# A diffusion backbone block on eight cores: z's projection in three fp32r passes, norm sums and ada tiles moved

## The chip, the cores and the metric

One Trainium2 chip, program on its 8 cores (cores 0 to 3 are one die, 4 to 7 the other). The metric is the device time of the slowest core in microseconds, median of several runs.

## What is computed

Two layers over 1024 latent tokens of width 1024, with 256 context tokens, all in fp32. Cut to what matters here:

```python
def modulate(x, g, shift, scale):
    return rmsnorm(x, g) * (1 + scale) + shift

# layer 0, hybrid_mixer
proj = u @ w_in                       # u = modulate(h, ...)
z, xbc, dt_raw, uv = jnp.split(proj, [o1, o2, o3], axis=-1)
...                                   # convolution of xbc, state-space scan: y
y = y.reshape(bsz, seq_len, SSD_D_INNER) * jax.nn.silu(z)
y_ssd = rmsnorm(y ...)
gate_u, v = jnp.split(jax.nn.gelu(uv), 2, axis=-1)
...                                   # layernorm of v, spatial gating: y_sg
out = jnp.concatenate([y_ssd, y_sg], axis=-1) @ w_out
# each layer: h = h + g1 * mixer; h = h + g2 * (square(relu(u @ w1)) @ w2)
# layer 1: mixer is conformer_conv (u @ w_pw1, depthwise convolution of 31 taps, layernorm, @ w_pw2)
sh1, sc1, g1, sh2, sc2, g2 = jnp.split(silu(c) @ ada_w[i] + ada_b[i], 6, axis=-1)
```

The result is the latent stream after a last rmsnorm.

## The kernel before

Every core owns 128 tokens and computes the first layer's scan for all of them; its own window is WIN = 158 columns (128 and 15 on each side), the whole sequence with halos COLS = 1350 columns in three segments of 450. Activations lie transposed, channels on the partitions, in 8 pieces of 128 (KT = 8). Weights come as units of 1 MB (128 x 2048) through ring slots on SyncE's queue, in the order of UNITS; a unit is loaded when the groups that used its slot are done (UNIT_END, line 437). A "group" is one accumulation in a PSUM bank; PLAN lists all groups in TensorE's order with their banks and with the engine that reads them, and every engine waits on counters of it. Nothing is scheduled at run time: each engine's program is written out by hand, and its queue is in order.

In order of time:
- **Head.** SyncE loads x (8 pieces), then the first ada0 units, few (all small tables, the triangles for the scan's sums at its end) and w_b (lines 422 to 457). ScalarE squares the 8 pieces of x (line 890), VectorE adds three pairs (1268), TensorE sums over channels in five turns of three matmuls (527), ScalarE makes rstd (894, 898). Then, per piece k, VectorE multiplies by rstd (1282), ScalarE applies the modulation (913), VectorE masks (1279) and TensorE runs ada products (507), dt (540) and B (544).
- **X's stage** (line 671). Eight tiles m. project_parts computes X in three fp32r passes over high and low parts: the high part of the weights is a rounded copy by ScalarE (x_weights_high, 1016), the low part a subtraction by VectorE (x_weights_low, 1432). Then turn_x(m - 1), which needs silu(4 + m - 1) (962, 964), which needs VectorE's convolve(4 + m - 1) (1379), and scan(m - 2). In VectorE's queue the ada tiles (modulations, ada_tile, 1234) stand between these: each is a row block of ada_w (0.5 MB, loaded by GpSimd's queue, 481, when the buffer is free; two buffers in this stage, five later), multiplied by silu(c) and summed. MODS_X gives how many stand in each tile m; 80 in all.
- **v** (gating_values, 688): four units in three fp32r passes of 256 columns, split by gating_high (1063) and gating_low (1444) into v_hi and v_lo.
- **z, gu** (gate, line 699, matmul 705): 16 groups of 8 fp32 matmuls of 158 columns with u's window uwin (1438). ScalarE applies silu to z (1122), VectorE multiplies y (1504). After gu's fourth group come the sums of y's squares (719).
- **s, out** (727, 740), then a norm: TensorE sums the squares of the 8 pieces of h (h_sums, 747), ScalarE makes rs (rsqrt, 1114, 1116), VectorE and ScalarE make the pieces of vb (1553, 1150).
- **w1, w2 of layer 0** (761, 772): 32 groups h1, squared by VectorE, with ada tiles after two of three (squares, 1556), then 8 groups h2, which VectorE adds to h (add_to_h, 1547) after two ada tiles each (line 1569) and, ahead of the last, after the bias of all modulations (1571).
- **Layer 1**: pw1 (834), the 31-tap convolution by VectorE and, for three tiles, by TensorE (1607, 841), layernorm, pw2 (862), w1 and w2 with fp32r passes of 512 columns (791, 804), transposes of the result (812), the last norm, the products with the final gain (1668) and eight stores (467).

An fp32 matmul leaves two records in the trace, an fp32r matmul one.

Of the kernel before, what the change touches and what calls it, by code (L numbers as in the profile page):

```python
# [20 lines left out]
F32 = mybir.dt.float32  # L21
# [5 lines left out]
P = 128  # L27
# [71 lines left out]
SQ_SUMS = [("sq_paired", 1, 0), ("sq_paired", 2, 2), ("sq_paired", 3, 0), ("sq_ready", 7, 2), ("sq_ready", 8, 3)]  # L99
# [90 lines left out]
MODS_X = [3, 5, 5, 5, 5, 4, 4, 2]  # L190
ADA_SMALL = sum(MODS_X)
# [48 lines left out]
def build_program():  # L240
# [129 lines left out]
    def high_rows(s, k0, k1):  # L370
# [13 lines left out]
    v_lo = lambda j: by_rows(ring_parts[:, SLOT[UNIT_NO["v", j]], :])  # L384
    otok = csil
# [12 lines left out]
    names = ("tri_loaded c_loaded cin_loaded cst_zero wb_loaded ada_turned par_loaded sg_loaded h_loaded out_stored acs_stored silu_c ada_used sq_ready sq_paired sq_used rstd_ready xr_ready "  # L398
# [3 lines left out]
             "sg_ready hsq_ready vm_ready vb_ready hid_ready c_ready mean_done w_high w_parted hid_high htok_ready vb_parted otok_ready diag_ready last_done last_ready "  # L402
# [14 lines left out]
    with es, nc.Block() as block:  # L417
# [3 lines left out]
        def _(sp):  # L421
# [15 lines left out]
            for no in range(len(UNITS)):  # L437
# [27 lines left out]
            for k in range(KT):  # L465
                sp.wait_ge(S["o_ready"], k + 1)
                sp.dma_start(out[:, k, :], ap[:, k, 0:P]).then_inc(S["out_stored"], 16)
            sp.wait_ge(S["out_stored"], 16 * KT)
# [20 lines left out]
        def _(pe):  # L489
# [34 lines left out]
            for n, (sem_, value, buf) in enumerate(SQ_SUMS):  # L524
                pe.wait_ge(S[sem_], value)
# [74 lines left out]
            def sums():  # L600

                pe.wait_ge(S["dtA_ready"], 1)
# [1161 lines left out]
```

## Time and profile before

| | us |
|---|---|
| median of 3 runs (lowest, highest) | 759.32 (758.68, 760.98) |
| the profiled execution, its own time | 764.98 |
| its span on the slowest core, 3 | 763.2 |
| spans of cores 0 to 7 | 751.6, 755.0, 751.8, 763.2, 749.6, 760.1, 761.7, 749.3 |
| busy on core 3: TensorE, its weight loads | 699.3 (92%), 621.4 (81%) |
| busy on core 3: VectorE, ScalarE, GpSimd | 465.0 (61%), 342.1 (45%), 56.4 (7%) |
| bytes moved, mean | 171.28 MB, 224 GB/s |

A span is the time from the first to the last instruction of a core. A row of the chain or the timeline begins with its start and its length in microseconds. A group of instructions ends with its busy time, the mean length of one in nanoseconds, and the idle time before them with what ended it. PE is TensorE, PEld its weight loads, DVE VectorE, ACT ScalarE, POOL GpSimd, SP SyncE.

### The profile page before, as it was taken

The numbers are of one execution on the slowest core, as the hardware profiler recorded it, in microseconds if no ns is written. First come the engines' busy times: TensorE is split into PE (matmuls) and PEld (weight loads), VectorE is DVE, ScalarE is ACT, GpSimd is POOL, SyncE is SP. The second block draws the span as 40 slices with busy tenths as digits, with TensorE's granted clock in tenths as the row PEclk, the third lists the DMA queues.
The fourth block names the chain that finished last, engine by engine and source line by source line (L and its number), as shares of the span: only waits on it lengthen the run. The fifth ranks groups of instructions, "written<-read, shape, count | busy, mean of one in ns | idle before, by whom it ended". The sixth has DMA issues, their size and how long they took to land.

```text
span 763.2 us, 12465 instructions; the slowest of 8 cores (749.3 to 763.2 us)
## 1 busy us (share of the span) xinstructions
PE 699.3 (92%) x4389; PEld 621.4 (81%) x4389; DVE 465.0 (61%) x839; ACT 342.1 (45%) x591; POOL 56.4 (7%) x92
## 2 busy tenths in 40 slices
PE   1799999899999989989998999899969988999996
PEld 0345579788889879979998999899959977788884
DVE  1253889878999786426434453332236984588884
ACT  4545665665566567114202111391021016578762
POOL 0000000111111000010010111111000000022000
PEclk9989999899999989999999999999989997999999
DMA  8994011656564554399899999999976601999960
GB/s 242 336 307 126 28 17 48 176 151 162 154 158 118 178 167 166 105 304 338 285 321 360 313 331 343 332 322 344 347 271 225 218 1 56 326 310 340 344 278 28
DMA packets 34572, 171.28 MB, mean 224 GB/s; under 512 B 3760, under 2 KB 8016, under 8 KB 20816
## 3 DMA queue, kind: packets, MB, share of 16 engines
q1 hardware_dynamic: 21472, 125.66, 49.5%
q0 software_dynamic: 11520, 41.95, 17.7%
q10 hardware_dynamic: 1520, 2.89, 1.6%
q8 instruction: 36, 0.59, 0.3%
q14 instruction: 24, 0.20, 0.1%
HBM read 169.93 MB, written 0.54 MB: 223 GB/s over the span
## 4 chain that ended last, share of the span: by engine, by line
PE 66%; DMA 20%; DVE 5%; issue 5%; ACT 2%; SPq 1%; DVEq 0%; ACTq 0%; POOLq 0%
DMA adar<-ada 14%; DMA ring<-units 6%; PE PS L791 6%; PE PS L804 6%; PE PS L688 5%; PE PS L574 5%; PE PS L575 5%; PE PS L576 5%; PE PS L740 5%; PE PS L761 4%; PE PS L834 4%; PE PS L705 4%; PE PS L633 4%; PE PS L560 3%; PE PS L544 2%
## 5 line engine op out<-in xcount | busy, mean ns | idle before, releaser
L1234 DVE SCALAR_TENSOR_TENSOR adar<-adar,csil 128x1024 f32<-128x1024 f32 x62 | 75.6, 1220 | 65.5 <-DMA adar<-ada 65.5
L575 PE MATMUL PS<-u_low,ring_parts 128*128 128x450 f32 x192 | 71.4, 372 | 0.0
L1379 DVE SCALAR_TENSOR_TENSOR arena<-arena,few_s 128x1152 f32<-128x1152 f32 (+1 forms) x88 | 68.7, 847 | 0.6
L481 POOL DMA_DIRECT2D adar<-ada x62 | 32.9, 531 | 417.6 <-DVE adar L1234 317.0
L772 PE MATMUL PS<-big,ring 128*128 128x158 f32 x384 | 52.6, 298 | 3.3 <-ACT zt L1175 2.7
L772 PEld LDWEIGHTS PS<-big,ring 128*128 128x128 f32 x384 | 51.9, 189 | 3.8 <-issue 3.7
L1639 DVE TENSOR_TENSOR w_lo<-ring,w_hi 128x2048 fp32r<-128x2048 f32 x20 | 45.8, 2292 | 12.8 <-ACT w_hi L1158 12.8
L1158 ACT ACTIVATE w_hi<-ring 128x2048 fp32r<-128x2048 f32 x20 | 38.4, 1922 | 18.0 <-PE PS L791 6.6
L1143 ACT ACTIVATE wd<-sm 128x158 f32<-128x158 f32 (+1 forms) x32 | 9.3, 319 | 82.6 <-DVE sm L1547 82.5
L761 PE MATMUL PS<-xsw,ring 128*128 128x158 f32 x320 | 44.0, 298 | 2.0 <-ACT xsw L1150 2.0
L761 PEld LDWEIGHTS PS<-xsw,ring 128*128 128x128 f32 x320 | 43.4, 189 | 2.3 <-issue 2.2
L705 PE MATMUL PS<-arena,ring 128*128 128x158 f32 x256 | 36.7, 306 | 3.7 <-DMA ring<-units 3.7
L705 PEld LDWEIGHTS PS<-arena,ring 128*128 128x128 f32 x256 | 36.2, 197 | 3.9 <-issue 3.9
L575 PEld LDWEIGHTS PS<-u_low,ring_parts 128*128 128x128 f32 x192 | 37.1, 193 | 2.9
L1175 ACT ACTIVATE zt<-PS 128x158 f32<-128x158 f32 x32 | 9.6, 303 | 64.5 <-PE PS L761 42.8
L1607 DVE SCALAR_TENSOR_TENSOR wtt<-y,few_s,wtt 128x128 f32<-128x128 f32 x135 | 37.4, 345 | 0.2 <-DVE yo L1607 0.2
L1234 DVE SCALAR_TENSOR_TENSOR prod<-prod,csil 128x1024 f32<-128x1024 f32 x18 | 22.0, 1222 | 25.0 <-DMA prod<-ada 25.0
L633 PE MATMUL PS<-xw,btok 128*128 128x256 f32 x144 | 32.4, 379 | 0.0
L574 PE MATMUL PS<-ring_rows,ring_parts 128*128 128x450 f32 x72 | 28.2, 392 | 3.3 <-DVE ring_parts L1432 3.3
L527 PE MATMUL PS<-arena,eye_s 128*128 128x450 f32 x30 | 14.1, 632 | 17.7 <-DVE arena L1268 17.7
L1639 DVE TENSOR_TENSOR w_lo<-big,w_hi 128x2048 fp32r<-128x2048 f32 x12 | 27.5, 2291 | 4.6 <-ACT w_hi L1158 4.4
L1547 DVE SCALAR_TENSOR_TENSOR sm<-PS,mod,sm 128x158 f32<-128x158 f32 (+1 forms) x32 | 10.9, 362 | 31.0 <-PE PS L740 22.7
(289 smaller groups left out, 1557.3 us busy)
## 6 DMA issues: line engine op xcount, KB each, us to landing
ring<-units SPq DMA_DIRECT2D x77, 1024.0 KB, 10.7
adar<-ada POOLq DMA_DIRECT2D x62, 512.0 KB, 6.5
big<-units SPq DMA_DIRECT2D x28, 1024.0 KB, 9.2
prod<-ada POOLq DMA_DIRECT2D x18, 512.0 KB, 18.0
big<-xT SPq DMA_DIRECT2D x8, 675.0 KB, 12.6
ring<-units SPq DMA_DIRECT2D x8, 512.0 KB, 4.6
abc<-acsD SPq DMA_DIRECT2D x8, 316.0 KB, 5.5
prod<-wb SPq DMA_DIRECT2D x1, 1024.0 KB, 26.5
```

What stands on the lines that cost most here:

```text
L574: pe.matmul(PS[:, b, 0:SEG], w_high[:, k, :], high.rearrange("p a n -> p (a n)"), start=k == 0, stop=False)
L575: pe.matmul(PS[:, b, 0:SEG], w_high[:, k, :], low, start=False, stop=False)
L633: ins = pe.matmul(PS[:, 6, 0:2 * P].rearrange("p (d e) -> p d e", d=2), btok[:, c, g * P:(g + 1) * P], xw[:, :, c * P:(c + 1) * P], start= ...
L705: ins = pe.matmul(PS[:, b, 0:WIN], w[:, k, m % 2 * P:(m % 2 + 1) * P], uwin[:, k, :], start=k == 0, stop=k == KT - 1)
L761: ins = pe.matmul(PS[:, b, 0:WIN], w[:, k, m % 2 * P:(m % 2 + 1) * P], vb[:, k, :], start=k == 0, stop=k == KT - 1)
L772: ins = pe.matmul(PS[:, b, 0:WIN], w[:, k % 16, :], hid[:, k, :], start=k == 0, stop=k == HT - 1)
L791: ins = pe.matmul(PS[:, b, :], x[:, k, :], w[:, i * CHUNK:(i + 1) * CHUNK], start=k == 0 and n == 0, stop=k == KT - 1 and n == 2)
L804: ins = pe.matmul(PS[:, 6 + half, :], x[:, k, :], w[:, c0:c0 + D // 2], start=k == 0 and n == 0, stop=k == HT - 1 and n == 2)
L1158: act.activation(w_hi[j % PART_BUFS][:, :], slot(SLOT[no]), ACT.Copy).then_inc(S["w_high"], 1)
L1234: dve.scalar_tensor_tensor(out=w, in0=w, scalar=1.0, in1=csil[:, :], op0=ALU.mult, op1=ALU.mult, accum_out=mod[:, t:t + 1]).then_inc(S["ad ...
L1379: ins = dve.scalar_tensor_tensor(out=dst, in0=src, scalar=w, in1=dst, op0=ALU.mult, op1=ALU.add)
L1639: dve.tensor_tensor(w_lo[buf][:, :], slot(SLOT[no]), w_hi[buf][:, :].bitcast(F32), ALU.subtract).then_inc(S["w_parted"], 1)
```

## The change

- z's groups become three fp32r passes each, of 158 columns: (window_hi, high weights), (window_lo, high), (window_hi, low). ScalarE copies uwin and the z units into high parts, VectorE subtracts for the low parts; v_hi is used again for the high weights.
- The squares are chained: VectorE adds pieces 1 to 5 to buffer 0 and piece 6 to 7, so that TensorE sums two buffers. rstd is made and used by segments.
- w_b comes in two halves and few in two parts, the second ones later.
- x_weights_high(2) and x_weights_low(2) move into tile m = 0; MODS_X spreads the ada tiles over more places, one of them inside convolve (after tap 2), with 35 instead of 33 in the stage. After squares, h2 has one tile per group instead of two (7 instead of 14); the last five and their bias come behind h_norm(1).
- For the norms of out, h2 of layer 0 and pw2 the first five sums stand ahead of the last group. The first two groups behind two of the norms run side by side, piece by piece (both).
- The last unit runs half by half, so that the halves of otok are copied apart; the final gain is applied ahead of rs, and the products and stores come in pairs.

The diff, cut to its core:

```diff
-SQ_SUMS = [("sq_paired", 1, 0), ("sq_paired", 2, 2), ("sq_paired", 3, 0), ("sq_ready", 7, 2), ("sq_ready", 8, 3)]
+SQ_IN = (0, 1, 2, 3, 1, 2, 3, 1)
+SQ_SUMS = ((5, 0), (6, 1))
...
-MODS_X = [3, 5, 5, 5, 5, 4, 4, 2]
-ADA_SMALL = sum(MODS_X)
+MODS_X = [(0, 0, 1, 1, 0, 1)] + [(1, 1, 1, 0, 1, 1)] * 6 + [(0, 0, 1, 0, 0, 1)]
+ADA_SMALL = sum(sum(m) for m in MODS_X)
...
+    window_hi = part("window_hi", [P, KT, WIN], "arena", 2 * COLS + 4)
+    window_lo = part("window_lo", [P, KT, WIN], "arena", 2 * COLS + 4 + KT * WIN)
+    z_lo = lambda j: by_rows(ring_parts[:, SLOT[UNIT_NO["z", j]], :])
...
+                first, rest = slice(0, FEW["tri"][0]), slice(*FEW["tri"])
                 if no == UNIT_NO["ada0", 0]:
-                    sp.dma_start(few[:, :], few_d).then_inc(S["par_loaded"], 16)
+                    sp.dma_start(few[:, first], few_d[:, first]).then_inc(S["par_loaded"], 16)
                 if no == UNIT_NO["ada0", 1]:
-                    sp.dma_start(w_b.rearrange("p k c -> p (k c)"), wb_d).then_inc(S["wb_loaded"], 16)
+                    sp.dma_start(w_b[:, 0:4, :].rearrange("p k c -> p (k c)"), wb_d[:, 0:D]).then_inc(S["wb_loaded"], 16)
+                if no == UNIT_NO["ada0", 2]:
+                    sp.dma_start(w_b[:, 4:8, :].rearrange("p k c -> p (k c)"), wb_d[:, D:2 * D]).then_inc(S["wb_rest"], 16)
+                if no == UNIT_NO["ada0", 4]:
+                    sp.dma_start(few[:, rest], few_d[:, rest]).then_inc(S["few_rest"], 16)
...
+            for k in range(0, KT, 2):
+                sp.wait_ge(S["o_ready"], k // 2 + 1)
+                sp.dma_start(out[:, k:k + 2, :], ap[:, k:k + 2, 0:P]).then_inc(S["out_stored"], 16)
+            sp.wait_ge(S["out_stored"], 16 * KT // 2)
...
+            for n, (added, buf) in enumerate(SQ_SUMS):
+                pe.wait_ge(S["sq_added"], added)
                 for s in range(NSEG):
-                    ins = pe.matmul(PS[:, s, 0:SEG], ones, sqx[buf][:, s * SEG:(s + 1) * SEG], start=n == 0, stop=n == len(SQ_SUMS) - 1)
-                ins.then_inc(S["sq_used"], 1)
+                    ins = pe.matmul(PS[:, s, 0:SEG], ones, sqx[buf][:, s * SEG:(s + 1) * SEG], start=n == 0, stop=n == 1)
+                    if n:
+                        ins.then_inc(S["sq_used"], 1)
...
+                if k == 4:
+                    pe.wait_ge(S["wb_rest"], 16)
...
-            pe.wait_ge(S["uwin_ready"], 1)
+            pe.wait_ge(S["window_parted"], 1)
             for m in range(KT):
-                gate("z", m)
+                pe.wait_ge(S["z_parted"], m // 2 + 1)
+                b = begin(("z", m))
+                cols = slice(m % 2 * P, (m % 2 + 1) * P)
+                for n, (x, w) in enumerate(((window_hi, v_hi[m // 2 % 2]), (window_lo, v_hi[m // 2 % 2]), (window_hi, z_lo(m // 2)))):
+                    for k in range(KT):
+                        ins = pe.matmul(PS[:, b, 0:WIN], w[:, k, cols], x[:, k, :], start=k == 0 and n == 0, stop=k == KT - 1 and n == 2)
+                ins.then_inc(group_done, 1)
...
+            SUM_FIRST = 5
+
+            def h_sums_first(norm, width):
+
+                for k in range(SUM_FIRST):
+                    pe.wait_ge(S["hsq_ready"], norm * KT + k + 1)
+                    pe.matmul(PS[:, 7, 0:width], ones, sqw[:, k, 0:width], start=k == 0, stop=False)
+
+            def h_sums_last(norm, width):
+
+                for k in range(SUM_FIRST, KT):
+                    pe.wait_ge(S["hsq_ready"], norm * KT + k + 1)
+                    ins = pe.matmul(PS[:, 7, 0:width], ones, sqw[:, k, 0:width], start=False, stop=k == KT - 1)
+                ins.then_inc(S["stat_done"], 1)
...
+            def both(first, second, w, columns, n):
+
+                banks = [begin(first), begin(second)]
                 for k in range(KT):
-                    pe.wait_ge(S["hsq_ready"], norm * KT + k + 1)
-                    ins = pe.matmul(PS[:, 7, 0:width], ones, sqw[:, k, 0:width], start=k == 0, stop=k == KT - 1)
-                ins.then_inc(S["stat_done"], 1)
+                    pe.wait_ge(S["vb_ready"], n * KT + k + 1)
+                    for b, c in zip(banks, columns):
+                        ins = pe.matmul(PS[:, b, 0:WIN], w[:, k, c:c + P], vb[:, k, :], start=k == 0, stop=k == KT - 1)
+                        if k == KT - 1:
+                            ins.then_inc(group_done, 1)
...
+                h_sums_last(0, WIN)
+                full_unit(pe, UNIT_NO["w1_0", 0])
+                both(("h1", 0), ("h1", 1), weights(UNIT_NO["w1_0", 0], 2 * P), (0, P), 0)
+                for m in range(2, HT):
...
+                for half in range(2):
+                    for i in range(2):
+                        c0 = i * D + half * D // 2
+                        for n, (x, w) in enumerate(((hid_hi, hi), (hid_hi, lo), (hid_lo, hi))):
+                            ins = pe.matmul(PS[:, 6 + half, :], x[:, HT - 2 + i, :], w[:, c0:c0 + D // 2], start=False, stop=i == 1 and n == 2)
+                    ins.then_inc(group_done if half else S["half_done"], 1)
+
                 for m in range(KT):
+                    if m % 4 == 0:
+                        pe.wait_ge(S["otok_ready"], m // 4 + 1)
...
+                if k >= 4:
+                    act.wait_ge(S["sq_added"], k - 3)
+                act.activation(sqx[SQ_IN[k]], u[:, k, :], ACT.Square).then_inc(S["sq_ready"], 1)
+                act.wait_ge(S["sq_used"], s + 1)
-            for s in range(NSEG):
-                seg = rstd[:, s * SEG:(s + 1) * SEG]
-                steps.settle(but=NSEG - 1 - s)
-                ins = act.activation(seg, seg, ACT.Exp, scale=-0.5)
-            ins.then_inc(S["rstd_ready"], 1)
+                steps.settle()
+                act.activation(seg, seg, ACT.Exp, scale=-0.5).then_inc(S["rstd_ready"], 1)
...
-                take(4 + m, window_sums if m == 0 else lambda i: x_weights_high(m + 1) if i == 1 and m < KT - 1 else None)
+                take(4 + m, window_sums if m == 0 else lambda i: x_weights_high(m + 1) if i == 1 and 2 <= m < KT - 1 else None)
...
+                if m == 0:
+                    x_weights_high(2)
...
+            act.wait_ge(S["uwin_ready"], 1)
+            act.wait_ge(S["turned"], GROUPS + KT)
+            act.activation(window_hi[:, :, :], uwin[:, :, :], ACT.Copy).then_inc(S["window_high"], 1)
+
+            def z_high(j):
+
+                no = UNIT_NO["z", j]
+                full_unit(act, no)
+                act.wait_ge(group_done, GROUP["z", 2 * j - 3] if j >= 2 else GROUP["v", 2 + j, 2])
+                act.activation(v_hi[j % 2], by_rows(slot(SLOT[no])), ACT.Copy).then_inc(S["z_high"], 1)
+
+            z_high(0)
+            z_high(1)
...
+                if m in (1, 3):
+                    z_high(m // 2 + 2)
...
+            for k in range(1, KT - 2):
+                dve.wait_ge(S["sq_ready"], k + 1)
+                if k > 1:
+                    dve.wait_ge(S["sq_added"], k - 1)
+                dve.tensor_tensor(sqx[0], sqx[0], sqx[SQ_IN[k]], ALU.add).then_inc(S["sq_added"], 1)
+            dve.wait_ge(S["sq_ready"], KT)
+            dve.tensor_tensor(sqx[1], sqx[1], sqx[3], ALU.add).then_inc(S["sq_added"], 1)
...
+                if k == 0:
+                    for s in range(NSEG):
+                        seg = slice(s * SEG, (s + 1) * SEG)
+                        dve.wait_ge(S["rstd_ready"], s + 1)
+                        ins = dve.tensor_tensor(u[:, k, seg], u[:, k, seg], rstd[:, seg], ALU.mult)
+                else:
+                    ins = dve.tensor_tensor(u[:, k, :], u[:, k, :], rstd, ALU.mult)
+                ins.then_inc(S["xr_ready"], 1)
...
+                some = iter(MODS_X[m])
+                if 2 <= m < KT - 1:
                     x_weights_low(m + 1)
                 if m == KT - 1:
                     gating_low(0)
                     gating_low(1)
                 modulations(next(some))
-                convolve(4 + m)
+                convolve(4 + m, lambda: modulations(next(some)))
                 if m == 0:
                     token_weights()
+                    x_weights_low(2)
                 modulations(next(some))
                 if m == 0:
 
+                    dve.wait_ge(S["few_rest"], 16)
                     dve.wait_ge(S["scores_done"], 1)
                     for d in range(2):
                         for g in range(GROUPS):
@@ -1477,6 +1556,7 @@
                     dve.wait_ge(S["sm_ready"], 4)
                 if m >= 1:
                     weigh_tiles(m - 1)
+                modulations(next(some))
...
+            def z_low(j):
+
+                dve.wait_ge(S["z_high"], j + 1)
+                dve.tensor_tensor(z_lo(j), by_rows(slot(SLOT[UNIT_NO["z", j]])), v_hi[j % 2].bitcast(F32), ALU.subtract).then_inc(S["z_parted"], 1)
+
+            dve.wait_ge(S["window_high"], 1)
+            dve.tensor_tensor(window_lo[:, :, :], uwin[:, :, :], window_hi[:, :, :].bitcast(F32), ALU.subtract).then_inc(S["window_parted"], 1)
+            z_low(0)
+            z_low(1)
...
-                    modulations(2)
-                else:
-                    ada_bias(48, N_ADA)
+                    modulations(1)
+                if m == KT - 2:
+                    ada_bias(48, N_ADA - KT)
...
+            modulations(5)
+            ada_bias(N_ADA - KT, N_ADA)
...
+                if m == 2:
+                    dve.wait_ge(S["otok_ready"], 1)
+                    dve.wait_ge(group_done, GROUP["part", PARTED - 1])
+                    dve.tensor_copy(otok[:, D // 2:D], PS[:, 7, :]).then_inc(S["otok_ready"], 1)
...
+            dve.wait_ge(read_by["dve"], READ["h2", 1, KT - 1][1])
+            for i in range(2):
+                steps.mark(dve.tensor_tensor(ap[:, 4 * i:4 * i + 4, 0:P], h[:, 4 * i:4 * i + 4, HC:HC + P],
+                                             par[:, PAR["fin_g"] + 4 * i:PAR["fin_g"] + 4 * i + 4].unsqueeze(2).to_broadcast([P, 4, P]), ALU.mult))
+            steps.settle()
             dve.wait_ge(S["rs_ready"], 6)
-            for k in range(KT):
-                dve.scalar_tensor_tensor(out=ap[:, k, 0:P], in0=h[:, k, HC:HC + P], scalar=col("fin_g", k), in1=rs[:, 0, 0:P],
-                                         op0=ALU.mult, op1=ALU.mult).then_inc(S["o_ready"], 1)
+            for k in range(0, KT, 2):
+                dve.tensor_tensor(ap[:, k:k + 2, 0:P], ap[:, k:k + 2, 0:P], rs[:, 0:1, 0:P].to_broadcast([P, 2, P]), ALU.mult).then_inc(S["o_ready"], 1)
```

## Rows read from the trace of the kernel before

**Rows 1.** The view of the cores.
```profile
core 3: 763.2 us, clock 0.969
...
core 6: 761.7 us, clock 0.967
```

**Rows 2.** The page's chain of work that ended last, shares of the span by engine.
```profile
PE 66%; DMA 20%; DVE 5%; issue 5%; ACT 2%; SPq 1%; DVEq 0%; ACTq 0%; POOLq 0%
```

**Rows 3.** The chain in order of time, core 3: start us, us, what.
```profile
158.25 0.98 PE PS L585 x9
...
319.13 8.58 PE PS L688 x72
...
327.78 11.99 DMA ring<-units
...
361.31 8.61 PE PS L705 x64
...
369.92 5.26 PE PS L727 x48
...
409.73 2.17 PE PS L747 x16
...
671.05 5.57 PE PS L791 x24
```

**Rows 4.** Timeline of ScalarE and VectorE, core 3: start us, us, engine, line, operation.
```profile
282.72 1.26 ACT L995 ACTIVATE wtt<-wtt 79x1264 f32<-79x1264 f32 x1
...
289.95 1.46 DVE L1389 TENSOR_TENSOR wtt<-wtt,sm 79x1264 f32<-79x1264 f32 x1
...
294.62 1.92 ACT L1063 ACTIVATE u_low<-ring 128x2048 fp32r<-128x2048 f32 x1
...
296.64 2.29 DVE L1444 TENSOR_TENSOR ring_parts<-ring,u_low 128x2048 fp32r<-128x2048 f32 x1 [2.55 <-ACT u_low L1063]
...
327.80 0.38 ACT L1091 ACTIVATE big<-PS 128x256 f32<-128x256 f32 x1 [2.46 <-PE PS L688]
```

**Rows 5.** Line 705 on cores 3, 6, 4: ns min/median/max, first and last start.
```profile
L705 PE MATMUL PS<-arena,ring x256: 295/297/469, 327.5 to 369.6; 128*128 128x158 f32 x128
L705 PE MATMUL PS<-arena,ring x256: 295/297/373, 329.6 to 368.1; 128*128 128x158 f32 x128
L705 PE MATMUL PS<-arena,ring x256: 294/297/373, 322.6 to 359.8; 128*128 128x158 f32 x128
```

**Rows 6.** The head, core 3: one window (GB/s last) and two rows of the timeline.
```profile
32.00:40.00 8.00, 3.02 (x40) 1.32 (x36) 4.20 (x10) 5.18 (x10) 0.00 (x0) 0.83 1.00 337
...
20.42 5.11 ACT L890 ACTIVATE arena<-big 128x1350 f32<-128x1350 f32 x4 [3.49 <-PE PS L527]
...
39.86 1.93 PE L507 MATMUL PS<-ring,cst 128*32 128x256 f32 x16 [1.88 <-DMA ring<-units]
```

**Rows 7.** X's second and third tile, core 3: a page's group, and timeline.
```profile
L574 PE MATMUL PS<-ring_rows,ring_parts 128*128 128x450 f32 x72 | 28.2, 392 | 3.3 <-DVE ring_parts L1432 3.3
...
146.21 6.58 DVE L1379 SCALAR_TENSOR_TENSOR arena<-arena,few_s 128x1152 f32<-128x1152 f32 x8
...
154.41 1.15 ACT L964 ACTIVATE arena<-arena 128x1152 f32<-128x1152 f32 x1
```

**Rows 8.** Sums behind h2: core 3's chain, core 3's timeline, core 6's timeline.
```profile
562.52 0.30 DVE sm L1547
...
563.39 0.88 PE PS L747 x2
...
556.03 1.78 PE L747 MATMUL PS<-wd,eye_s 128*128 128x158 f32 x12
...
556.34 1.78 PE L747 MATMUL PS<-wd,eye_s 128*128 128x158 f32 x12
...
561.88 0.86 PE L747 MATMUL PS<-wd,eye_s 128*128 128x158 f32 x2 [0.33 <-ACT wd L1143]
```

**Rows 9.** Timeline of SyncE's queue at the end, core 3.
```profile
758.07 3.65 SPq L467 DMA_DIRECT2D out<-y  x8
```

More of the change, by code:

```diff
@@ L729, in _ @@
             for m in range(KT):
+                if m == KT - 1:
+                    h_sums_first(0, WIN)
                 no = UNIT_NO["out", m]
@@ L794, in mlp_in_parts @@
                         turn_chunk(q - 1)
-                for j in range(FIRST, PARTED):
+                for j in range(FIRST, PARTED - 1):
                     hi, lo = w_hi[j % PART_BUFS], w_lo[j % PART_BUFS]
@@ L822, in _ @@
             mlp()
-            h_sums(1, WIN)
-            for t in range(KT):
+            h_sums_last(1, WIN)
+            full_unit(pe, UNIT_NO["pw1", 0])
+            both(("pa", 0), ("pg", 0), weights(UNIT_NO["pw1", 0], 2 * P), (0, P), 1)
+            for t in range(1, KT):
                 no = UNIT_NO["pw1", t]
@@ L831, in _ @@
                     for k in range(KT):
-                        if t == 0 and half == 0:
-                            pe.wait_ge(S["vb_ready"], KT + k + 1)
                         ins = pe.matmul(PS[:, b, 0:WIN], w[:, k, half * P:(half + 1) * P], vb[:, k, :], start=k == 0, stop=k == KT - 1)
@@ L864, in _ @@
             mlp_in_parts()
-            h_sums(3, P)
+            h_sums_first(3, P)
+            h_sums_last(3, P)
         @block.scalar
@@ L1221, in _ @@
                     hidden_high(n // 2 - 2)
-            read(("part", PARTED - 1))
+            act.wait_ge(S["half_done"], 1)
             act.activation(otok[:, 0:D // 2], PS[:, 6, :], ACT.Copy).then_inc(S["otok_ready"], 1)
@@ L1263, in first_modulation @@
                                          op0=ALU.add, op1=ALU.mult).then_inc(S["mod_ready"], 1)
-            for n in range(3):
-                dve.wait_ge(S["sq_ready"], 2 * n + 2)
-                a = sqx[2 * n % 4]
-                dve.tensor_tensor(a, a, sqx[(2 * n + 1) % 4], ALU.add).then_inc(S["sq_paired"], 1)
+            for k in range(1, KT - 2):
[5 more added lines that the diff above has]
+            dve.tensor_tensor(sqx[1], sqx[1], sqx[3], ALU.add).then_inc(S["sq_added"], 1)
             dve.wait_ge(S["par_loaded"], 16 * N_PAR_LOADS)
-            dve.wait_ge(S["rstd_ready"], 1)
             marks = halo[:, 0:NT * 4].rearrange("p (c w) -> p c w", w=4)
@@ L1281, in _ @@
             for k in range(KT):
-                dve.tensor_tensor(u[:, k, :], u[:, k, :], rstd, ALU.mult).then_inc(S["xr_ready"], 1)
+                if k == 0:
[6 more added lines that the diff above has]
+                ins.then_inc(S["xr_ready"], 1)
                 if k:
@@ L1363, in _, with convolve @@
             read_act = lambda name: dve.wait_ge(read_by["act"], READ[name][1])
-            def convolve(n):
+            def convolve(n, between=lambda: None):
                 kind, i = ITEMS[n]
@@ L1381, in convolve @@
                             steps.mark(ins)
+                    if tap == 2:
+                        between()
                 ins.then_inc(S["conv_done"], 1)
@@ L1459, in _ @@
             for m in range(KT):
-                some = iter([MODS_X[m] - 3, 1, 1, 1] if MODS_X[m] > 2 else [0, 1, 0, 1])
-                if 1 <= m < KT - 1:
+                some = iter(MODS_X[m])
+                if 2 <= m < KT - 1:
                     x_weights_low(m + 1)
@@ L1507, in _ @@
                 gated(m)
+                if m in (1, 3):
+                    z_low(m // 2 + 2)
                 modulations(m % 2)
```

32 lines of the change are left out of this document (10 added, 22 removed).

## The prediction, made before the change was built

> **What bounds the kernel now.** I read the cores first: the time is the slowest core's span, core 3's, with core 6 1.5 us below it [rows 1]. The slowest core's chain is two thirds TensorE; most of the rest is transfers [rows 2]. In order of time [rows 3] the chain is nearly solid TensorE work from 278 to 447 us, apart from a wait for the third z unit at 327.8. So before 447 us whatever lengthens TensorE's own work, or leaves it idle, moves the end, while work of ScalarE and VectorE counts only where TensorE stands and waits. From 447 to 562 us the chain runs over VectorE, which adds the last h2 group only after its queue of ada tiles.
>
> **Z's projection: what a pass costs.** Before, z is 64 fp32 matmuls of 158 columns. 64 records of line 705 take 8.61 us [rows 3], 134 ns each, and a matmul leaves two records: 17.2 us for z. After, each of the 64 becomes three fp32r passes, 192. No row has fp32r under 256 columns. Their spacing with 256 columns is 8.58/72 = 119 ns [rows 3]. But two other rows show what a load of 128 weight columns costs when little or nothing else is in the way: nine transposes in 0.98 us, 109 ns each, and the 48 records of line 727, 32 of which stream only 15 columns, in 5.26 us, 110 ns each [rows 3]. So a pass of 158 columns cannot profit from its few columns: I take 112 ns, near these two, and the bounds are 109 and 119. 192 x 0.112 = 21.5 us, 4.3 us more than fp32.
> The Trainium skill, "TensorE: Matmul & The Clock Gate", section LDWEIGHTS, puts a load at the number of its columns over 1.2 GHz, 107 ns here, which speaks against three narrow passes; these rows agree (109). The same page's "Back-to-back issue gap" gives a stream of load and matmul 81 ns at 128 columns; by that, an estimate for 128 to 158 columns, z would take about 16 us, but the transposes of 128 columns here take 109.
>
> **Z's projection: what comes ahead of it.** Before, TensorE goes from the last v group (end 327.7) straight into z. After, it waits for a chain that the change puts behind take_v(3) on ScalarE's queue: the last v read 0.4; window_hi, 1264 elements, 1.26; z_high(0), 1.92; z_low(0) on VectorE, 2.29 (window_lo, 1.46, lies beside z_high) [rows 4]; with hand-offs 6.1 us. TensorE then restarts at half clock: about 0.8 us more. Later units are in time: z_high(2) can start 12.5 us after the last v group, when the unit has just landed (12.0 us [rows 3]), and is split at 17, when groups 2 and 3 end (17.7); z_high(3), at 22.3 against 23.1. What is queued behind the new copies on ScalarE are z's own silus, behind the new subtractions on VectorE the statistics of v; both have 20 us until they are wanted. So from the last v group to the end of z: 6.1 + 0.8 + 21.5 = 28.4 us. Before, it is all of line 705 less gu's 17.2 and the 2.15 of the sums between: core 3 23.0, core 6 19.4, core 4 18.2 [rows 5]. The stage costs +5.4 on core 3, +9.0 on core 6, +10.3 on core 4. It is dearest where z had no wait of its own.
>
> **The head.** TensorE starts the u loop at 39.86, when unit ada0_2 lands; the queue moves 337 GB/s without a break [rows 6]. Ahead of that unit the change takes away half of w_b (0.52 MB) and the triangles of few (888 x 512 B, 0.45 MB): 0.98 MB / 337 = 2.9 us. That holds if u is ready: behind the last square, which ends at 25.5 [rows 6], three matmuls now stand where most of fifteen did, and I put rstd at 32 and u_ready(1) at 36. Had that chain gained nothing, u_ready(1) would come at 39.6 as before and the head would gain 0.3. I take -2.9 us. The postponed parts land before k = 4 and before the sums.
>
> **X's stage.** x_weights_low(2) stood behind three ada tiles and let TensorE idle for 3.3 us [rows 7], until 140.6, and run at half clock after it. It now comes before them. But convolve(5) still waits for the reload of two tile buffers and ends at 152.7, silu(5) at 155.6 [rows 7]; turn_x(1) needs that, and TensorE, done with X2 at about 152, would now wait there and restart cold, instead of turning at 158.25 [rows 3]. Gain 2.65 less that cold restart: I take -0.5 (0 to -3). Two more ada tiles fall into this stage, covered by VectorE's slack of some 1.5 us of 21.8.
>
> **Sums ahead of last groups.** Eight sums take 2.17 us behind the last group [rows 3]; the last square is ready about 1.0 us after it (0.87 from the start of the add to the sum [rows 8], and a hand-off), hidden by seven sums. With five ahead, the last group ends 1.34 later, and 1.0 + 0.27 follow: +0.4 each for norms 0, 1 and 2, +1.15 together. Two groups per vb piece (both) hide its pace of 0.33 against 0.27 us: -0.45 twice, -0.9.
>
> **Seven ada tiles fewer before the last h2 group.** On core 3 the sums begin at 556.03 and would end 2.17 later; they end at 564.27: 6.1 us of waiting. Core 6: 556.34 to 562.74, 4.2 [rows 8]. It falls away, since the transfers of seven tiles (3.7 MB, some 10 us) leave the queue. Five tiles move behind h_norm(1): 6.2 us of VectorE, beside 5.5 us in which it waited for the first sigmoid; the second gate value keeps its time, and if that cover were gone this would cost 6. The three microseconds that TensorE waits at the end of h1 stay, as those tiles don't move.
>
> **The tail.** Half of otok is copied and turned during the last six matmuls (sums end 0.9 earlier), and eight products and eight stores, issued in 3.65 us [rows 9], become four of each with the gain already applied: -2.5 us (-1.5 to -3).
>
> **Sum.** Core 3: -2.9 -0.5 +5.4 +1.15 -0.9 -6.1 -2.5 = -6.35, to 756.9. Core 6: with +9.0 and -4.2, -0.95, to 760.75. The slowest becomes core 6, 2.45 us under 763.2. The profiled execution took 764.98 (span and 1.8 around it), 5.7 above the median of 759.32; I take the same step from the median: **757.0 us**.
>
> **Rivals.**
> *The wait that pays is not there.* The place is the end of h2. Where VectorE is not behind with ada tiles, nothing is gained, while z costs its full 28.4 us. Core 4 is such a core: -2.9 -0.5 +10.3 +1.15 -0.9 -2.5 = +4.65. The median runs are 5.7 us shorter than the profiled one, so their slow cores wait less; if as little as core 4, 764. It decides where z's loss and the ada wait together come to more than zero, a wait under about 2 us on a core like 6. Against it: all three slowest cores show the wait. Chance 0.24.
> *Loads don't bind.* If an fp32r load is hidden, 256 columns at 119 and 512 at 232 ns (24 in 5.57 us) [rows 3] extrapolate to 76 ns; z2 and z3 are then paced by their splits and the stage takes 24.3 us: 753. For it: line 688's 119 alone doesn't show what binds; against: the 109 and 110. Chance 0.13.
> The Trainium skill, same page, section on Fast Weight Load, says inputs other than FP32 load faster; should fp32r count so, this is the result. No run here shows it.
> *Narrow fp32r runs at fp32's pace.* Each pass 268 ns: z 51.5 us, +30: 787. No row under 256 columns excludes it. Chance 0.07.
> *X's shift holds in full, and VectorE's relief shortens the h2 stage too.* -3 more: 754. Chance 0.14.
>
> **The numbers.** My forecast has 0.42 and spans 754.5 to 760.5 by its bounds. The range, 750.5 to 765, takes in all but the last of the slower cases. A measurement of this kernel tells some 0.3% (2.3 us) from no change. Forecast and limit, 757.04, coincide: half of the first case is faster. Faster: 0.21 + 0.13 + 0.12 = 0.46. Same: 0.21 + 0.08 + 0.02 = 0.31. Slower: 0.16 + 0.07 = 0.23.
>
> **What would show it.** The u loop starts near 37. Records of the z passes lie 109 to 119 ns apart; 76 or 268 would name a rival. TensorE is idle for 6 us before z, and it ends 28 us after the last v group on every core. The wait inside the sums near 556 is gone, and gate value 0 comes 1 us late but gate value 1 does not. The last sums end 0.9 us sooner and the stores 2.5. I am wrong in kind if TensorE waits for z's splits again between groups, if the five moved tiles delay the convolutions of the conformer stage, or if the cores' order doesn't change.

## The result and the profile after

The changed kernel is slower: 1.032 times the time of before (95% interval 1.028 to 1.0355), 784.5 us (the ratio times 760.4) against 760.4. The profiled execution took 786.0, its slowest span is core 6's 784.2. (More than half of the changed kernel's executions were disturbed on one die; the ratio leaves them out.) I had predicted 757.0, in a range from 750.5 to 765.0.

The cores of the changed kernel first. Before, the slowest were at 763.2 and 761.7 with a clock of 0.969 and 0.967 [rows 1].

```profile
core 3: 780.5 us, clock 0.949
core 4: 779.4 us, clock 0.944
...
core 6: 784.2 us, clock 0.943
```

All eight cores lose 17 to 30 us, and all eight lose clock (0.966 to 0.978 before, 0.943 to 0.955 after). Next, the chain in order of time on core 6, from the last v group to the token gate (start us, us, what):

```profile
317.65 8.58 PE PS L701 x72
...
326.72 1.26 ACT window_hi L1163
327.98 1.81 ACT u_low L1170
...
329.88 2.30 DVE ring_parts L1575
...
332.42 41.22 PE PS L728 x192
373.64 10.44 PE PS L718 x64
384.09 2.15 PE PS L738 x16
386.24 8.61 PE PS L718 x64
394.85 5.26 PE PS L761 x48
```

The wait ahead of z is as predicted, 6.2 us with the three pieces of work that I named in it. The 192 passes of line 728 take 41.2 us in place of 21.5, on all eight cores alike; a late transfer would differ from core to core. The first half of gu behind them takes 10.44 us on core 6, the second 8.61 as before. Windows of the same core (length, PE busy, PEld, DVE, ACT, POOL, granted clock, DMA share, GB/s) say why:

```profile
333.00:373.00 40.00, 40.00 (x189) 40.00 (x189) 15.47 (x25) 5.82 (x10) 1.58 (x3) 0.50 0.48 175
374.00:377.00 3.00, 3.00 (x13) 3.00 (x13) 2.34 (x5) 2.86 (x6) 0.76 (x1) 0.50 0.75 205
378.00:385.00 7.00, 7.00 (x54) 7.00 (x53) 7.00 (x7) 2.36 (x10) 0.00 (x0) 1.00 0.65 239
```

For 40 us TensorE is busy without a break and its clock is 0.50, the 1.2 GHz level. The clock returns some 3.5 us after gu's fp32 matmuls have begun, with as many columns each, 158. The duration of a pass, line 728 (min/median/max ns, first and last start, form), shows the same; one stands, the other two sets of 64 are within 2 ns:

```profile
L728 PE MATMUL PS<-window_lo,u_low x64: 415/416/418, 334.2 to 371.5; 128*128 128x158 f32 x64
```

The rest of the change did in this profile mostly what its steps say, in smaller sizes. X's stage on core 3, and core 6's chain around the last h2 group:

```profile
153.11 2.15 PE PS L597 x9
...
155.69 5.35 PE PS L646 x18
```

```profile
575.20 1.34 PE PS L747 x10
576.54 8.63 PE PS L813 x64
...
586.23 0.52 PE PS L753 x2
...
588.72 6.21 PE PS L785 x32
594.93 5.12 PE PS L885 x38
```

Nine transposes in 2.15 us, where they took 0.98 [rows 3]: TensorE waited for turn_x(1) and restarted at 1.2 GHz, as forecast. In the sums behind h2 nothing waits any more for ada tiles (before: [rows 8]). Both groups side by side, line 785, take 6.21 us here and 4.54 behind the output projection: the first at 1.2 GHz for most of its length.

### The profile page after: what moved, and what is told of

It is laid out like the page before. It is cut to its first block, busy times and chain, and to the rows that moved or that the text cites. A ratio compares the mean times of both kernels' runs of the same rounds, so it can differ in the third digit from the quotient of the medians.

```text
span 784.2 us, 12594 instructions; the slowest of 8 cores (770.8 to 784.2 us)
## 1 busy us (share of the span) xinstructions
PE 715.6 (91%) x4435; PEld 643.3 (82%) x4435; DVE 480.8 (61%) x848; ACT 351.3 (45%) x596; POOL 56.4 (7%) x92
## 3 DMA queue, kind: packets, MB, share of 16 engines
q0 software_dynamic: 11520, 41.95, 16.5%
## 4 chain that ended last, share of the span: by engine, by line
PE 71%; DMA 10%; DVE 8%; issue 6%; ACT 2%; SPq 1%; DVEq 0%; ACTq 0%; POOLq 0%
PE PS L813 9%; PE PS L832 6%; PE PS L845 5%; PE PS L728 5%; DMA prod<-ada 5%; PE PS L701 5%; DMA ring<-units 5%; PE PS L776 4%; PE PS L646 4%; PE PS L586 3%; PE PS L587 3%; PE PS L588 3%; PE PS L572 3%; PE PS L800 3%; PE PS L718 2%
## 5 line engine op out<-in xcount | busy, mean ns | idle before, releaser
L813 PEld LDWEIGHTS PS<-big,ring 128*128 128x128 f32 x384 | 53.6, 194 | 4.4 <-issue 4.4
L800 PE MATMUL PS<-xsw,ring 128*128 128x158 f32 x288 | 39.3, 297 | 0.0
L800 PEld LDWEIGHTS PS<-xsw,ring 128*128 128x128 f32 x288 | 39.0, 190 | 0.0
L988 ACT ACTIVATE arena<-PS 128x450 f32<-128x450 f32 (+1 forms) x32 | 16.3, 529 | 34.0 <-PE PS L588 25.5
L646 PEld LDWEIGHTS PS<-xw,btok 128*128 128x128 f32 x144 | 27.7, 197 | 3.6
L536 PE MATMUL PS<-arena,eye_s 128*128 128x450 f32 x12 | 7.7, 820 | 23.0 <-DVE arena L1335 23.0
## 6 DMA issues: line engine op xcount, KB each, us to landing
big<-xT SPq DMA_DIRECT2D x8, 675.0 KB, 12.3
```

Source lines behind the costliest of these rows:

```text
L646: ins = pe.matmul(PS[:, 6, 0:2 * P].rearrange("p (d e) -> p d e", d=2), btok[:, c, g * P:(g + 1) * P], xw[:, :, c * P:(c + 1) * P], start= ...
L800: ins = pe.matmul(PS[:, b, 0:WIN], w[:, k, m % 2 * P:(m % 2 + 1) * P], vb[:, k, :], start=k == 0, stop=k == KT - 1)
L813: ins = pe.matmul(PS[:, b, 0:WIN], w[:, k % 16, :], hid[:, k, :], start=k == 0, stop=k == HT - 1)
```

## The experiments

Theory A, formed on these lines: the passes cost the 112 ns that I put, at 2.4 GHz; the wait ahead of z takes the clock, and 158-column fp32r passes do not bring it back. Rivals: the passes lose the clock by themselves (B), or cost 216 ns at either clock (C). Ratios are to the kernel before on the same chip.

**1. Z back in fp32, all else kept.**
```diff
-            pe.wait_ge(S["window_parted"], 1)
+            pe.wait_ge(S["uwin_ready"], 1)
             for m in range(KT):
-                pe.wait_ge(S["z_parted"], m // 2 + 1)
...
+                gate("z", m)
```


> The changed kernel with z's projection put back to 64 fp32 matmuls on z's own weights and window (no split of window or weights, no wait for them); all other edits stay. Theory: the z stage alone made the kernel slower, because its passes ran at half clock, 216 ns each; on core 6 the stretch from the last v group to the start of the output projection took 73.9 us against 43.8 before, and all other edits together are worth -7.6 there and -8.5 on core 3. So the stretch falls back to 42 to 44 us, the clock stays up in it, and the kernel takes 8 us less than before, 750 to 754. Rival 'the other edits cost too' (ada tiles and sums late elsewhere, hidden by z's length so far): within 2 us of before, 758 to 762. The wait for the third z unit that stood in z before may come back on some cores.

0.9963 (0.9936 to 0.9991). The loss is gone, so it is z's; but the slowest core gains 2.8 us, not 8. The mean of the eight spans falls by 4.9 us (755.4 to 750.5), the mean of the times only by 2.5. One place where a gain is handed back is the queue of units: on core 3 z again waits for its third unit, and reaches its last quarter only at 340.42 (chain in time):

```profile
324.85 15.32 DMA ring<-units
...
340.42 13.20 PE PS L718 x96
```

**2. The gap filled.**
```diff
+            pe.wait_ge(S["uwin_ready"], 1)
+            b = begin(("z", 0))
+            for i in range(23):
+                pe.matmul(PS[:, b, 0:WIN], ones, uwin[:, i % KT, :], start=True, stop=True)
             pe.wait_ge(S["window_parted"], 1)
...
```


> The changed kernel, with 23 fp32 matmuls of 158 columns of no use (ones against u's window, into z's own bank, overwritten after) ahead of z's wait, 6.2 us of work in the 6.2 us in which TensorE stood. The output stays the same. Theory A, 'the gap took the clock': the passes keep whatever clock they are started at; z starts at 2.4 GHz, passes lie 107 to 112 ns apart, z takes 21 us in place of 41.2, gu's first half 8.6 in place of 10.4: 22 us less than the changed kernel, 762 to 765. Rival B, 'the narrow passes lose the clock themselves': the granted clock falls within z, for all or most of it the passes lie 216 ns apart, z takes 35 to 41 us, and the time is 780 to 786. Rival C, 'the pass costs 216 ns at either clock': the clock stays at 1.0 and z still takes 41 us.

1.0043 (1.002 to 1.0067), 765.0. The chain in time and line 733 (z's passes there) on core 6:

```profile
323.22 6.19 PE PS L724 x46
329.41 21.55 PE PS L733 x192
350.96 8.65 PE PS L718 x64
```
```profile
L733 PE MATMUL PS<-window_lo,u_low x64: 272/275/278, 330.3 to 349.8; 128*128 128x158 f32 x64
```

This settles it. Same passes, same start, same operands; 21.55 us in place of 41.22, 112 ns a pass, on all eight cores, and gu's first half is back at 8.65. B and C fall. 6.2 us of useless work save some 19 us.

**3 and 4. Wider passes, with the gap and without it.**
```diff
+            wide = lambda x, k: 2 * P if k < KT - 1 else WIN
...
-                        ins = pe.matmul(PS[:, b, 0:WIN], w[:, k, cols], x[:, k, :],
+                        ins = pe.matmul(PS[:, b, 0:wide(x, k)], w[:, k, cols], x.rearrange("p k c -> p (k c)")[:, k * WIN:k * WIN + wide(x, k)],
```


> The changed kernel, where 168 of z's 192 passes stream 256 columns in place of 158 (the 98 after the window are the next block's and go to columns of the bank that nobody reads; the 24 passes on the last block stay at 158). Same output. TensorE still stands 6.2 us ahead of z. Theory 'the narrowness of the passes keeps the clock down': with 256 columns a pass keeps the array busy as in the v stage, the clock comes back within a few us as it did at the start of gu, and from there passes lie 119 ns apart: z takes 23 to 27 us although each pass does more, and the time is 14 to 18 us under the changed kernel, 766 to 771. Rival 'fp32r passes after a gap stay slow whatever their width': at half clock 256 columns cost at least 213 ns plus what isn't hidden, 238 as twice 119: z takes 45 us, 788 to 791.

> Both of the last two edits together: 23 fp32 matmuls of no use fill the wait, and 168 of the 192 passes stream 256 columns. Same output. Under every theory but 'a pass costs 216 ns whatever its width and clock' the clock stays at 1.0 throughout and z takes 168 x 119 + 24 x 112 = 22.7 us; the time is then 763 to 767. If theory A holds (passes keep their clock), this is 1.5 us slower than the run with the filler alone; if rival B holds (narrow passes lose the clock), it is 15 us or more faster than that run.

With the gap (run 3): the slowest span of its profiled execution is 764.6, 19.6 under the changed kernel's; there is no interval for its time. Core 6's windows:

```profile
327.00:331.00 4.00, 3.61 (x18) 3.64 (x19) 4.00 (x5) 1.04 (x2) 0.00 (x0) 0.53 0.96 298
331.00:352.00 21.00, 21.00 (x179) 21.00 (x179) 12.25 (x22) 5.87 (x10) 1.58 (x3) 1.00 0.71 248
```

The clock is back 3.4 us after the restart here, 3.0 to 5.9 us after it over the eight cores, and z takes 24.4 us (24 to 25.6 over the cores) although it streams half as many columns again. With the gap filled too (run 4: 1.012, 1.0064 to 1.0175) z takes 22.8 us against 21.6 with narrow passes, 1.2 more where theory A allowed 1.5. The whole was some 6 us slower than run 2, and z doesn't explain that. In the profiled execution seven cores end at 761.3 us or earlier; only core 6 reaches 767.5, and it is late before z begins (its last v group ends at 330.98, the others' between 317.3 and 323.6). Why it is late stays open.

**5. The splits earlier, no filler.** On ScalarE window_hi moves ahead of the last copy of the states, z_high(0) ahead of the reads of v's last groups.
```diff
             take_v(2)
+            act.activation(window_hi[:, :, :], uwin[:, :, :], ACT.Copy).then_inc(S["window_high"], 1)
             copy_states(KT - 1)
...
+            z_high(0)
...
             take_v(3)
-            act.activation(window_hi[:, :, :], uwin[:, :, :], ACT.Copy).then_inc(S["window_high"], 1)
-            z_high(0)
             z_high(1)
```


> The changed kernel, all three passes kept, with two of its splits earlier on ScalarE: the window's high part ahead of the last copy of the scan's states, z_high(0) ahead of the reads of v's last groups; the subtractions stay where they stand on VectorE, which reaches them earlier. No filler. Same output. Theory 'the gap took the clock, and nothing else': the last v group ends, TensorE goes on at once (gap under 1 us), the clock stays 1.0, passes lie 112 ns apart, z takes 21.6 us; against the run with the filler (765.9) the 6.2 us of gap are gone as well: 758 to 761. Rival 'the early splits delay the scan or v': ScalarE's 3.2 us come ahead of its copy of the states, the y products wait, and the last v groups end 1 to 3 us later: 761 to 764. Rival 'a short gap is enough': if 1 to 3 us of gap are left and the clock falls in them, z takes 41 us again, 778 or more.

1.0154 (1.0129 to 1.018), 774: wrong by 13 us, and the most useful miss. Two of the eight cores:

```profile
core 4: 744.3 us, clock 0.984
...
core 7: 773.5 us, clock 0.957
```

On every core z starts at once, and on every core it waits once, for the low half of the third unit's weights. Cores 1, 2 and 4 wait 0.9 to 1.8 us, keep the clock, go through z in 23 us and end at 744 to 749. The other five lose it. Core 7 waits longest (chain in time):

```profile
323.86 11.52 DMA ring<-units
...
335.52 1.92 ACT u_low L1165
...
337.54 2.30 DVE ring_parts L1575
...
340.09 20.74 PE PS L728 x96
```

The unit's transfer is as long as before (11.99 [rows 3]), and two splits now stand behind it. TensorE stands for over 5 us, loses the clock, and the last 96 passes take 20.74 us; on core 4 they take 10.92. On cores 0, 3, 5 and 6 the wait is only 1.3 to 2.0 us. Core 5 (timeline, the wait in brackets, then two windows):

```profile
335.92 1.09 PE L728 MATMUL PS<-window_hi,u_low 128*128 128x158 f32 x8 [1.27 <-DVE ring_parts L1575]
...
337.00:338.00 1.00, 1.00 (x9) 1.00 (x8) 0.28 (x2) 0.89 (x1) 0.53 (x1) 0.70 1.03 332
338.00:340.00 2.00, 2.00 (x12) 2.00 (x11) 0.87 (x1) 1.03 (x1) 0.00 (x0) 0.50 0.93 315
```

The passes begin again at 2.4 GHz, and the clock falls 1.5 us into them. So the gap had only moved, and the rival 'a short gap is enough' came true in the place where I hadn't looked for it.

**9. The same with passes of 256 columns**, the edit of run 3 on top of that of run 5.

> The run with early splits (no gap ahead of z), with 168 of the 192 passes streaming 256 columns as in the wide run. Same output. In the early-splits run three cores never stood in z (z 23 us, spans 744 to 749) and five stood for the third z unit and its two splits, fell to 1.2 GHz there and took 31 to 37 us. Theory: narrow passes don't bring the clock back, wide ones do within 4 us; so on the waiting cores z falls from 32 to 37 us to 28 to 30 (23 and a wait of 3 to 6 and a restart of 1), and the time from 783 to 761 to 766. Rival 'what costs there is the wait itself': the spans of the waiting cores stay within 2 us of the early-splits run, 764 to 775 in its profile, and the time above 772.

1.0068 (1.0044 to 1.0091), 766.7; a little above my range. Core 2, which waited 2.9 us for the third unit in this execution:

```profile
323.76 9.44 DMA ring<-units
...
337.90 14.24 PE PS L729 x96
```

Z takes 23.3 to 28.6 us over the cores, where it took 22.7 to 37.2 in run 5. On the cores that wait, the wait stays and the clock behind it costs little (96 passes in 14.24 us, cold start included, against 20.74). The rival falls. That the time is 0.7 us above my range is too little to read anything into.

**8. Half a filler.** Some 3 us of gap stay.
```diff
-            for i in range(23):
+            for i in range(12):
```

> The changed kernel with 12 useless fp32 matmuls in place of 23 ahead of z's wait: 3.2 us of work, then some 3 us in which TensorE stands. Same output. Question: how much of a gap is needed for z to lose its clock. In the changed kernel the clock was still 1.0 for some 3 us after the last v group and fell then. Theory 'only a gap as long as that takes it': the clock stays 1.0 at z's start, z takes 21.6 us, time 763 to 766. Rival 'a gap of 3 us is enough on some cores' (as ahead of the conformer's projection, where it fell during 2.6 us of standing): on those cores z takes 41 us, and the time is 783 to 787 if one of them is among the slow ones.

1.0359 (1.0328 to 1.0389), from two executions. Spans and clocks fall into two kinds, in one and the same execution:

```profile
core 2: 755.3 us, clock 0.980
core 3: 782.0 us, clock 0.943
...
core 5: 750.8 us, clock 0.979
core 6: 785.0 us, clock 0.943
```

Cores 2 and 5 pass through z in 21.6 us, the other six need 39 to 41. So 3 us of standing is a draw between two results 20 us apart, and with eight cores the time is the losers'. On cores 3 and 6 the clock fell only 2 us into the passes, on the other four 0.2 to 0.4 us into them. That passes begun at 2.4 GHz keep it is shown only where no gap lies shortly ahead (run 2).

**12. The filler behind the gap.**
```diff
             pe.wait_ge(S["window_parted"], 1)
+            pe.wait_ge(S["z_parted"], 1)
+            b = begin(("z", 0))
+            for i in range(10):
+                pe.matmul(PS[:, b, 0:WIN], ones, uwin[:, i % KT, :], start=True, stop=True)
...
```

> The changed kernel with its 6.2 us gap, and ten useless fp32 matmuls of 158 columns (ones against u's window, into z's own bank) between the end of the wait and the first pass. Same output. At 1.2 GHz they take 0.54 us each, 0.27 once the clock is back; at the start of gu it was back some 3.5 us after the first fp32 matmul. Theory 'the passes keep the clock that they find': the clock is 1.0 before or at the first pass, the passes lie 112 ns apart, z's passes take 21.6 us after 4.5 us of filler, and the time is 16 us under the changed kernel, 767 to 771. Rival 'after a gap, narrow passes lose the clock again': z takes 35 us or more, 783 to 790.

772.5 (one execution). Core 6's windows, filler and z:

```profile
326.00:331.00 5.00, 4.74 (x18) 4.77 (x19) 5.00 (x7) 0.92 (x2) 0.00 (x0) 0.50 0.98 363
332.00:353.00 21.00, 21.00 (x190) 21.00 (x190) 10.24 (x18) 5.73 (x9) 1.58 (x3) 1.00 0.50 171
```

Z's passes take 21.5 us, on the other cores up to 22.0. The clock is back before the first pass on cores 0, 2 and 3 and within 0.7 us of it on the other five, and it stays. The filler costs 5.6 us on core 6, more than I put, and the time is 1.5 us above the range; the mechanism is as expected.

**11. Z's projection alone, in the kernel before**: the hunks of the change on windows, z_high, z_low and the passes, nothing else.
```diff
-            pe.wait_ge(S["uwin_ready"], 1)
+            pe.wait_ge(S["window_parted"], 1)
             for m in range(KT):
-                gate("z", m)
+                pe.wait_ge(S["z_parted"], m // 2 + 1)
...
```

> The kernel before with z's projection alone changed: window and weights split on ScalarE and VectorE behind v's last group, 192 fp32r passes of 158 columns. Theory: the loss is this part's own and independent of the others: gap 6.2 us, clock at 0.5, passes 216 ns apart, from the last v group to the gate values 73.9 us in place of 42 to 48: 24 to 28 us over before, 786 to 790, ratio 1.032 to 1.037. Rival 'the other edits bring z into this' (the earlier start of the u loop or of X lets units come later): less than 15 us over before.

1.0386 (1.0358 to 1.0414), slightly above the range. Core 5's chain in time:

```profile
334.04 41.22 PE PS L718 x192
375.25 10.32 PE PS L708 x64
```

The very same 41.22 us. The other edits have no part in it.

**6, 7 and 10. The other edits, on top of run 1.** In run 6 all eight sums of a norm stand behind its last group; in run 7 the ada tiles, 12 of the 14 before, stand beside the h2 groups again; run 10 has both.
```diff
-            SUM_FIRST = 5
+            SUM_FIRST = 0
```
```diff
-                    modulations(1)
+                    modulations(2 if m < 5 else 1)
...
-            modulations(5)
-            ada_bias(N_ADA - KT, N_ADA)
```


> The run with z back in fp32, with all eight sums of squares of each norm behind its last group again (no sums ahead of it). Theory of the prediction: the sums ahead put 1.34 us ahead of the last group and hide less than that, +0.4 us a norm, so undoing them gives 1.2 us (three norms ahead): about 1 us faster than the fp32-z run, 0.9950 of before; too little for a verdict, but in its trace the stretch from the start of the output projection to the end of its sums would be 0.4 us shorter. Rival 'the sums ahead pay': they shorten the stretch in which TensorE has no dense work ahead of both(); with all eight behind, the stretch is longer by up to 1 us and the time 1 to 3 us above the fp32-z run.

> The run with z back in fp32, with VectorE's ada tiles beside the h2 groups as many as all but before: twelve of them (2, 2, 2, 2, 2, 1, 1) ahead of the last group, none behind the norm. Theory of the prediction: VectorE is late at the last groups by the tiles' arrival, the sums wait inside, 4 to 6 us on slow cores and nothing on quick ones: on the three slowest cores the stretch from the end of h2 to the first group of the conformer's projection is 3 us or more longer than in the fp32-z run, and the time 2 to 5 us above it (1.000 to 1.003 of before). Rival 'the slowest core gains nothing from it' (what the tiles wait for moves to another wait ahead): within 1 us of the fp32-z run.

> Z in fp32, all eight sums behind the last groups, and the ada tiles beside the h2 groups (2, 2, 2, 2, 2, 1, 1, none behind the norm): what is left of the change is the head, the order in X's stage, two groups side by side after each norm, two tiles moved into X's stage, and the tail. Theory from the two runs apart (0.9914 and 0.9947 against 0.9963 for z in fp32 alone): the moved tiles are worth nothing in the slowest core, so this equals the sums-last run, 754 to 756 (0.990 to 0.993). Rival of the prediction's ada term, now without the sums ahead of the last group: the tiles late again, 2 to 4 us slower, 757 to 759.

Run 6: 0.9914 (0.9888 to 0.994), 755.1; run 7: 0.9947 (0.9923 to 0.997); run 10: 0.9923 (0.99 to 0.9946), 756.1. The sums ahead cost more than I put. Core 2 at the output projection, run 1, then run 6 (chain in time):

```profile
395.06 1.34 PE PS L741 x10
396.40 4.32 PE PS L770 x32
...
401.77 0.52 PE PS L747 x2
...
402.37 0.31 ACT rs L1167
```
```profile
384.90 18.84 PE PS L770 x140
403.74 2.17 PE PS L747 x16
...
405.99 0.31 ACT rs L1167
```

From the end of the last group to the norm's logarithm: 1.65 us with five sums ahead (400.72 to 402.37), 2.25 with all behind. 1.34 us spent to save 0.6: +0.74. From record to record it is +0.76 for this norm, +0.77 for the one behind h2 and +0.80 for the one behind pw2, in the mean over the eight cores; 2.3 in all, against my 1.15. The mean span, 4.9 us under before's in run 1, is 7.2 under it in run 6. The two ratios lie 3.7 us apart, but their intervals just overlap. Run 7 isn't 2 to 5 us slower than run 1, as I had expected, and run 10 equals run 6: moving five ada tiles behind the norm is worth nothing in the time. The wait that was to come back in run 7 isn't there: from the start of the last h2 group to the first group of the conformer's projection all eight cores take 12.6 us, as in run 1 (the sums ahead of that group not counted). Runs 6 and 10 are the best versions here, 0.8 to 0.9% under the kernel before.

## Why the prediction was wrong

**Failed: the restart ahead of z, "TensorE then restarts at half clock: about 0.8 us more".** I had seen the gap, its 6.1 us (6.2 measured on every core), and that the clock would be down after it. I carried the price of such a restart over from stages of fp32 and of wide fp32r passes. For this stage it was, on core 6, 19.6 us in z (41.2 less 21.6) and 1.8 in gu: 21.4 in place of 0.8. 757.0 and these 20.6 make 777.6. The rest of the way to 784.5 is about what the other edits fell short by, -9.9 us on core 6 by my sum and -2.8 by run 1. (My terms for core 6 add up to -0.85 and not -0.95; the slip of 0.1 changes nothing.)

**Right: 112 ns a pass.** Measured 112 at 2.4 GHz (21.55 us for 192), 216 at 1.2 GHz, about double. "Loads don't bind" (76 ns) and "fp32's pace" (268 ns) both fall. The latter was the only rival in which I allowed for anything like this loss, with 0.07, and its mechanism is wrong; that a clock once lost might stay lost was not among the cases.

The Trainium skill, "TensorE: Matmul & The Clock Gate", section "The HAM clock gate", has the clock return after a while of sustained activity. Here 192 back-to-back passes in 41.2 us did not bring it back, while passes of 256 columns (run 3) ran at 2.4 GHz again after 3.0 to 5.9 us: the measurement decides. The same page's "HAM oscillation" advises to restructure so that TensorE doesn't wait in such a stage, or to pad the narrow side; run 2, where TensorE doesn't wait, and run 3, where the passes are wider, agree (21.6 and 24.4 us for 41.2).

**The other steps**, the slowest core first (core 3 of the two profiles; the starts and ends of each line on TensorE):

| step | predicted | measured |
|---|---|---|
| head, start of the u loop | -2.9 | -4.1; mean of the cores -2.5 |
| X's stage | -0.5 | +0.4; mean -0.8 |
| last v group to the end of the token gate | +5.4 | +25.8 |
| output projection and h1 | -0.05 | +0.4 |
| h2 to the end of pw1 | -6.15 | -3.9 |
| pw2 and its norm | +0.4 | +0.3 |
| tail | -2.5 | -1.6 |

The head was right in size in the mean (-2.5 for -2.9). In the tail the stores shrink as I said, from 3.65 us [rows 9] to

```profile
776.68 1.98 SPq L476 DMA_DIRECT2D out<-y  x4
```

but the halved copy and turning gave nearly nothing beside it: the second half waits for VectorE's copy behind the first adds.

The ada wait was real in the profiled execution before: from the start of the last h2 group to the conformer's projection five cores took 16.5 to 19.1 us and the other three 12.9 to 13.2; after the change all eight took 12.3, and 1.3 more for the sums ahead of that group. Core 3 gained 3.9 us where I put 6.15, as the sums ahead and a cold start of both() took a part; core 4 gained nothing, as said. But run 7, with 12 of the 14 tiles ahead of the last group again, doesn't have the wait either, so which edit removed it stays open, and no run prices it in the time. Of the 11.75 us that I took off core 3 for everything but z, the time shows 2.8 (run 1). That fits the rival "the wait that pays is not there", by which the slow cores of the median wait less than those of the profiled execution, 5.7 us above it; it isn't shown. I quoted it and still took the step from the profiled execution.

The core order came out as predicted in the profiled execution, core 6 the slowest, but that was luck: in the other one that the ratio counts it is the second fastest (771.3 us, core 0 the slowest with 781.6). Z ended 47.4 us after the last v group on every core, not 28. Gate value 0 came 0.6 us late and gate value 1 did not: right.

## What to carry to other kernels

Before you split fp32 work into fp32r passes of few columns, look at what stands ahead of it: a wait of 3 to 6 us there cost as much as the stage itself (on six of eight cores where it was 3), and within the stage a wait of 1.3 us was enough to lose the clock for all that followed. Fill the gap, widen the passes (256 columns in run 3), or keep the fp32 matmuls; here fp32 was the best (0.9963, against 1.0043 with the gap filled and 1.0068 with early splits and wide passes). When a sum rests on a wait of one profiled execution that is above the median, price the median's core too.

## What the runs showed of the hardware that I had not expected

- Fp32r passes of 158 columns after a 6.2 us gap stayed at 1.2 GHz for 41.2 us of unbroken work, on all eight cores and in two kernels; started at 2.4 GHz without a gap they stayed there for 21.6 us. After the same gap fp32r passes of 256 columns had the clock back within 3.0 to 5.9 us (run 3), and the fp32 matmuls of 158 columns behind z within 2.2 to 3.7, over the eight cores.
- With a gap of about 3 us the cores of one execution split, two at 21.6 us for z and six at 39 to 41; on two of the six the clock fell only 2 us after the passes had begun.
- Within the narrow passes (run 5) waits of 0.9 to 1.8 us left the clock at 2.4 GHz on three cores, and waits of 1.3 to 2.0 us took it on four others, on three of them 0.6 to 1.5 us after the passes had begun again. It then stayed at 1.2 GHz until the fp32 matmuls of gu.
- A 158-column pass with its load takes 216 ns at 1.2 GHz and 112 at 2.4 GHz, about the ratio of the clocks.
